# First norm factor behind the projections, bias tables by shifted loads of one line, first weight tile ahead of x

## The diff under test

The norm factor is no longer in the input of the first products. `x_high` and `x_low` are made from x times gain, as x lands; the factor is a property of a token, so it is multiplied in afterwards: for q and k when VectorE (instead of ScalarE) takes the product out of PSUM (`take_products`), for v when the turned values are copied, as a scale per partition (`rstd_col`, three copies per value tile in the place of two), and for the forget logits on VectorE. The squares and their sums move behind tiles 0 and 1 in TensorE's order. The bias line is stored to DRAM once (25 KB), and the tables are loaded from it by 5 DMAs whose partition p starts p values further, so the window attention's queries are written and read back in reversed order (`backwards`). The condition vector is loaded as one row, and TensorE spreads it over the partitions. The small inputs move from ACT's queue to POOL's, the first two w_ada tiles wait until x has landed, and SP issues weight tile 0 ahead of x. Cut to its core:

```diff
@@ -192,6 +192,12 @@
+def backwards(a):
+    step, n = a.ap[-1]
+    return bass.AP(a.tensor, a.offset + step * (n - 1), list(a.ap[:-1]) + [[-step, n]])
@@ -279,13 +285,13 @@
+        rstd_col = put("rstd_col", [P, len(TILE_COLS)])
...
-        normed1 = put("normed1", [P, DC, N1], probs_at)
@@ -465,9 +471,10 @@
+            sp.dma_start(ring[:, 0, :], weights[0]).then_inc(landed[0], 16)
...
-            for t in range(RING):
+            for t in range(1, RING):
@@ -486,38 +493,28 @@
-            pool.dma_start(cond[:, :], cond_row.partition_broadcast(P)).then_inc(s["cond_landed"], 16)
+            pool.dma_start(rel_sb[0:BUCKETS, :], rel).then_inc(s["bias_in_landed"], 16)
+            pool.dma_start(consts1[0:BUCKETS, FEW_ROWS:], const1[0:BUCKETS, FEW_ROWS:]).then_inc(s["bias_in_landed"], 16)
+            pool.dma_start(cond[0:1, :], cond_row).then_inc(s["cond_landed"], 16)
+            pool.dma_start(w_f_sb, w_f).then_inc(s["first_landed"], 16)
+            pool.dma_start(bf_sb[0:HEADS, :], b_f).then_inc(s["first_landed"], 16)
+            pool.wait_ge(s["bias_vec_set"], 2)
+            pool.dma_start(bias_line, bias_vec[0:HEADS, :]).then_inc(s["bias_stored"], 16)
+            for q in range(4):
+                pool.wait_ge(x_landed[q], 16)
...
-            pool.wait_ge(s["bias_vec_set"], 2)
-            def rows(section, nk):
-                at, _, _, u0 = section
-                vector = bias_vec[0:HEADS, :]
-                return bass.AP(vector.tensor, vector.offset + at - u0, [vector.ap[0], [-1, P], [1, nk]])
-            def store(table, k0, nk, section):
-                pool.dma_start(table[:, :, k0:k0 + nk], rows(section, nk)).then_inc(s["bias_stored"], 16)
-            store(bias1_rows, 0, P, BIAS_OWN)
-            store(bias1_rows, P, P, BIAS_PREV)
-            store(bias1_rows, 2 * P, META, BIAS_META1)
-            store(bias0_rows, 0, P, BIAS_OWN)
-            store(bias0_rows, P, META, BIAS_META0)
+            pool.wait_ge(s["bias_stored"], 16)
+            for table, k0, nk, at in ((bias1, 0, P, BIAS_OWN[0]), (bias1, P, P, BIAS_PREV[0]), (bias1, 2 * P, META, BIAS_META1[0]),
+                                      (bias0, 0, P, BIAS_OWN[0]), (bias0, P, META, BIAS_META0[0])):
+                shifted = bass.AP(bias_line.tensor, bias_line.offset + at, [[1, P], [N_BIAS, HEADS], [1, nk]])
+                pool.dma_start(table[:, :, k0:k0 + nk], shifted).then_inc(s["bias_tables_landed"], 16)
...
-            fetch_modulation(2)
-            fetch_modulation(3)
-            pool.wait_ge(s["bias_stored"], 16 * 5)
-            for table, stored in ((bias1, bias1_rows), (bias0, bias0_rows)):
-                pool.dma_start(table[:, :, :], stored.rearrange("h q k -> q h k")).then_inc(s["bias_tables_landed"], 16)
-            for j in range(4, N_ADA):
+            for j in range(2, N_ADA):
@@ -564,10 +561,9 @@
-            act.dma_start(w_f_sb, w_f).then_inc(s["first_landed"], 16)
-            act.dma_start(bf_sb[0:HEADS, :], b_f).then_inc(s["first_landed"], 16)
-            act.dma_start(rel_sb[0:BUCKETS, :], rel).then_inc(s["first_landed"], 16)
-            act.dma_start(consts1[0:BUCKETS, FEW_ROWS:], const1[0:BUCKETS, FEW_ROWS:]).then_inc(s["first_landed"], 16)
+            act.wait_ge(s["cond_landed"], 16)
+            nc.scalar.activation(cond[0:1, :], cond[0:1, :], ACT.Silu).then_inc(s["cond_row_set"], 1)
+            log_exp_tables()
@@ -608,16 +604,20 @@
-            act.wait_ge(s["cond_landed"], 16)
-            nc.scalar.activation(cond[:, :], cond[:, :], ACT.Silu).then_inc(s["cond_set"], 1)
...
+            high_to(1)
+            act.wait_ge(s["vec_landed"], 16)
...
+                for c in (2 * q, 2 * q + 1):
+                    ins = nc.scalar.activation(x_high[:, c, :], resid[:, c, :], ACT.Identity, scale=vcols("pre_mix")[:, c:c + 1])
+                ins.then_inc(s["x_high_set"], 1)
+            for q in range(4):
+                if q % 2 == 0:
+                    high_to(2 + q // 2)
...
-            log_exp_tables()
+            high_to(4)
...
-            high_to(1)
-            x_highs(normed1, N1, 0)
@@ -630,12 +630,9 @@
-                n = qk1_cols(j)
-                evacuate(T_QK1 + j, qk[:, j, 0:n], bank[(R_QK1 + j) % 4][:, 0:n], scale=DH ** -0.5 if n == N2 else 1.0)
+                high_to(T_QK1 + j + 1 + LEAD)
...
-                    act.wait_ge(s["forget_done"], 1)
-                    nc.scalar.activation(f_work[0:HEADS, 0, :], bank[6][0:HEADS, 0:N1], ACT.Copy).then_inc(s["forget_taken"], 1)
@@ -646,11 +643,13 @@
+            act.wait_ge(s["rstd_turned"], 1)
...
-                nc.scalar.activation(v_nat[:, 0:2, j * P:(j + 1) * P], b[:, 0:2, :], ACT.Copy)
-                nc.scalar.activation(v_nat[0:META, 2, j * P:(j + 1) * P], b[0:META, 2, :], ACT.Copy).then_inc(s["proj_evacuated"], 1)
+                for t, (_, n) in enumerate(TILE_COLS):
+                    ins = nc.scalar.activation(v_nat[0:n, t, j * P:(j + 1) * P], b[0:n, t, :], ACT.Copy, scale=rstd_col[0:n, t:t + 1])
+                ins.then_inc(s["proj_evacuated"], 1)
@@ -841,8 +840,10 @@
-                if r >= 4:
-                    pe.wait_ge(s["proj_evacuated"], r - 3)
+                if r >= 4 + N_QK1:
+                    pe.wait_ge(s["proj_evacuated"], r - 3 - N_QK1)
+                elif r >= 4:
+                    pe.wait_ge(s["products_taken"], r - 3)
@@ -868,20 +869,25 @@
-            for q in range(4):
-                sum_paired(q, N1)
-            squared[0] += 4
-            pe.wait_ge(s["first_landed"], 16 * 4)
+            pe.wait_ge(s["bias_in_landed"], 16 * 2)
...
+            pe.wait_ge(s["cond_row_set"], 1)
+            for half in range(2):
+                ins = nc.tensor.matmul(bank[2 + half][:, :], ones[0:1, :], cond[0:1, 512 * half:512 * (half + 1)], start=True, stop=True)
+            ins.then_inc(s["cond_spread"], 1)
+            pe.wait_ge(s["cond_set"], 2)
...
+                    for q in range(4):
+                        sum_paired(q, N1)
+                    squared[0] += 4
+                    pe.wait_ge(s["forget_weights_set"], 1)
...
-                        ins = nc.tensor.matmul(bank[6][0:HEADS, 0:N1], w_f_sb[:, c, :], normed1[:, c, :], start=(c == 0), stop=(c == DC - 1))
+                        ins = nc.tensor.matmul(bank[6][0:HEADS, 0:N1], w_f_sb[:, c, :], resid[:, c, :], start=(c == 0), stop=(c == DC - 1))
@@ -898,11 +904,12 @@
-            pe.wait_ge(s["forget_taken"], 1)
...
+            for t, (c0, n) in enumerate(TILE_COLS):
+                ins = nc.tensor.transpose(bank[4][0:n, 2 * HEADS + t:2 * HEADS + t + 1], rstd[0:1, c0:c0 + n], ident[0:1, 0:1])
@@ -924,7 +931,7 @@
-                    lhs, rhs = ((qk[rows, c, q0:q0 + P], qk[rows, 4, k0:k0 + nk]) if kind == 0
+                    lhs, rhs = ((qk[rows, c, P - q0:2 * P - q0], qk[rows, 4, k0:k0 + nk]) if kind == 0
@@ -1261,33 +1269,58 @@
-                        dve.wait_ge(s["cond_set"], 1)
+                        dve.wait_ge(s["cond_set"], 2)
...
-            for q in range(4):
-                dve.wait_ge(s["squared"], q + 1)
-                nc.vector.tensor_tensor(squares[:, 2 * q, :], squares[:, 2 * q, :], squares[:, 2 * q + 1, :], ALU.add).then_inc(s["squares_added"], 1)
-            dve.wait_ge(s["vec_landed"], 16)
-            dve.wait_ge(s["rstd_set"], 1)
-            layer_input(0, "pre_mix", resid, normed1, N1)
-            dve.wait_ge(s["first_landed"], 16 * 4)
...
-            low_to(2 * LEAD - 1)
+            dve.wait_ge(s["cond_spread"], 1)
+            for half in range(2):
+                nc.vector.tensor_copy(cond[:, 512 * half:512 * (half + 1)], bank[2 + half][:, :]).then_inc(s["cond_set"], 1)
+            low_to(1)
+            dve.wait_ge(s["vec_landed"], 16)
+            for q in range(4):
+                dve.wait_ge(s["x_high_set"], q + 1)
+                for c in pair(q):
+                    ins = nc.vector.scalar_tensor_tensor(out=x_low[:, c, :], in0=resid[:, c, :], scalar=vcols("pre_mix")[:, c:c + 1],
+                                                         in1=x_high[:, c, :].bitcast(F32), op0=ALU.mult, op1=ALU.subtract)
+                ins.then_inc(s["x_low_set"], 1)
+            for q in range(4):
+                if q % 2 == 0:
+                    low_to(2 + q // 2)
+                dve.wait_ge(s["squared"], q + 1)
+                nc.vector.tensor_tensor(squares[:, 2 * q, :], squares[:, 2 * q, :], squares[:, 2 * q + 1, :], ALU.add).then_inc(s["squares_added"], 1)
+            dve.wait_ge(s["first_landed"], 16 * 2)
+            nc.vector.tensor_tensor(w_f_sb[:, :, :], w_f_sb[:, :, :], vcols("pre_mix").unsqueeze(2).broadcast_to([P, DC, HEADS]),
+                                    ALU.mult).then_inc(s["forget_weights_set"], 1)
+            low_to(4)
+            def take_products(t):
+                for j in range(taken[0], min(t, N_QK1)):
+                    n = qk1_cols(j)
+                    dve.wait_ge(s["tile_used"], j + 1)
```

(45 more changed lines are left out.)

12 lines of the change are left out of this document (6 added, 6 removed).

## What the kernel has to compute

```
h    = concat(meta, x)                       # 272 x 1024
hn   = h * rsqrt(mean(h*h) + eps) * gain     # "pre_mix" norm: one factor per token, one gain per feature
proj = hn @ w_in                             # q, k, v of two attentions, and the forget logits
o_a  = sliding window attention with a relative position bias (32 buckets x 8 heads) and sinks
o_b  = forgetting attention: logit[t, s] += sum of log sigmoid(f_j), s < j <= t
h    = h + norm(concat(o_a, o_b) @ w_out);  h = h + norm(swiglu(norm(h)))
```

## Baseline

| | |
|---|---|
| time, median of 3 runs | 612.24 us (605.97 to 652.51) |
| profiled execution, its time | 611.21 us |
| its span on the slowest core (core 3) | 609.4 us |
| spans of the 8 cores | 595.4 to 609.4 us |
| TensorE busy | 477.2 us (78%) |
| VectorE, ScalarE, POOL busy | 339.8, 209.5, 107.1 us |
| DMA | 134.72 MB, mean 221 GB/s |

### Its profile

One profiled execution on the slowest core, in us unless ns is written; L12 is line 12 of the kernel. 1 busy time (PEld: TensorE's weight loads), 2 busy tenths in 40 slices (PEclk: granted clock), 3 DMA queues, 4 the chain that ended last, 5 costly groups with the idle time before them and its releaser, 6 DMA issues.

```text
span 609.4 us, 8300 instructions; the slowest of 8 cores (595.4 to 609.4 us)
## 1 busy us (share of the span) xinstructions
PE 477.2 (78%) x3331; PEld 371.7 (61%) x3331; DVE 339.8 (56%) x691; ACT 209.5 (34%) x385; POOL 107.1 (18%) x140
## 2 busy tenths in 40 slices
PE   6891059989998999999998999979988500365495
PEld 2681059866894999999998999847634300010022
DVE  1840046897545677788786665695323607983302
ACT  3630104288654554454454444452321001000000
POOL 1210011100000011111110110210000660775810
PEclk9696559999999999999998999999979755689988
DMA  8899987720481489899998898797613695899990
GB/s 241 278 68 105 138 295 241 237 90 2 162 228 50 143 264 305 298 295 318 289 303 270 270 269 272 230 323 204 233 58 151 222 262 205 240 312 330 306 307 29
DMA packets 38054, 134.72 MB, mean 221 GB/s; under 512 B 4928, under 2 KB 5312, under 8 KB 37856
## 3 DMA queue, kind: packets, MB, share of 16 engines
q0 software_dynamic: 19616, 71.43, 41.1%
q1 hardware_dynamic: 18000, 62.35, 33.1%
q10 hardware_dynamic: 400, 0.42, 0.3%
HBM read 132.33 MB, written 1.84 MB: 220 GB/s over the span
## 4 chain that ended last, share of the span: by engine, by line
PE 56%; DMA 17%; DVE 12%; POOL 5%; another core or an unknown queue 5%; issue 3%; ACT 3%; SPq 0%; DVEq 0%; POOLq 0%
PE psum L860 10%; PE psum L862 10%; PE psum L861 10%; DMA ada_slots<-w_ada 9%; DMA v_rows<-down_experts,expert 5%; PE psum L1010 4%; PE psum L1009 4%; PE psum L1011 3%; POOL v_rows L534 3%; PE psum L1042 3%; PE psum L955 2%; DMA resid<-x_t 2%; PE psum L1203 2%; POOL u_rows L534 2%
## 5 line engine op out<-in xcount | busy, mean ns | idle before, releaser
L860 PE MATMUL psum<-x_high,w_high 128*128 128x256 f32 (+1 forms) x592 | 171.3, 289 | 40.3 <-DVE ring_low L1236 34.4
L862 PE MATMUL psum<-x_high,ring_low 128*128 128x256 f32 (+1 forms) x592 | 169.2, 286 | 0.0
L861 PE MATMUL psum<-x_low,w_high 128*128 128x256 f32 (+1 forms) x592 | 169.2, 286 | 0.0
L860 PEld LDWEIGHTS psum<-x_high,w_high 128*128 128x128 f32 x592 | 114.0, 193 | 46.4 <-issue 43.2
L1236 DVE TENSOR_TENSOR ring_low<-ring,w_high 128x1024 fp32r<-128x1024 f32 x96 | 116.4, 1220 | 35.4 <-ACT w_high L595 35.4
L595 ACT ACTIVATE w_high<-ring 128x1024 fp32r<-128x1024 f32 x96 | 101.1, 1055 | 74.5 <-DMA ring<-weights 27.2
L862 PEld LDWEIGHTS psum<-x_high,ring_low 128*128 128x128 f32 x592 | 114.2, 193 | 0.0
L861 PEld LDWEIGHTS psum<-x_low,w_high 128*128 128x128 f32 x592 | 113.7, 192 | 0.1
L1203 PE MATMUL psum<-v_rows,weighted 128*32 128x512 f32 x128 | 52.2, 698 | 63.1 <-issue 48.1
L1267 DVE CUSTOM_DVE_ANT_0 ada_slots<-ada_slots,cond 128x1024 f32<-128x1024 f32 x48 | 58.5, 1220 | 64.9 <-DMA ada_slots<-w_ada 64.9
L1203 PEld LDWEIGHTS psum<-v_rows,weighted 128*32 128x32 f32 x128 | 10.9, 120 | 103.9 <-issue 81.0
(11 more groups left out here) (237 smaller groups left out, 493.7 us busy)
## 6 DMA issues: line engine op xcount, KB each, us to landing
ring<-weights SPq DMA_DIRECT2D x110, 512.0 KB, 5.9
ada_slots<-w_ada POOLq DMA_DIRECT2D x48, 512.0 KB, 6.4
late<-weights POOLq DMA_DIRECT2D x12, 512.0 KB, 10.9
ring<-weights_q SPq DMA_DIRECT2D x8, 384.0 KB, 4.0
bias_rows<-bias_vec POOLq DMA_DIRECT2D x3, 512.0 KB, 28.0
small_sb<-small POOLq DMA_DIRECT2D x1, 1536.0 KB, 10.1
resid<-x_t SPq DMA_DIRECT2D x4, 272.0 KB, 6.3
bias<-bias_rows POOLq DMA_DIRECT2D x1, 1088.0 KB, 8.6
```

The costliest lines, as they stand in the source:

```text
L860: nc.tensor.matmul(b[:, 0:n], cut_cols(high, c), xh, start=(c == 0), stop=False)
L861: nc.tensor.matmul(b[:, 0:n], cut_cols(high, c), xl, start=False, stop=False)
L862: ins = nc.tensor.matmul(b[:, 0:n], cut_cols(low, c), xh, start=False, stop=(c == DC - 1))
```

## Timing with the edit

New time over old: 0.9438, so faster.

The changed kernel takes **576.26 us** (median of 6 runs) where the kernel before takes 611.57 in the same runs: a ratio of 0.9438, 95% interval 0.9393 to 0.9482. The forecast was 572.7, range 563 to 592. The profiled execution took 574.59 us; its slowest core is core 7, which had been core 3.

What follows compares the result with a forecast made beforehand. Bound by TensorE's 34.4 us hole, its queues starved by row-by-row bias stores. 34.4 + 2.4 + 4.7 - 2.0 - 1.0 = 38.5 us gained, so 611.2 - 38.5 = 572.7 us; range 563 to 592.

Steps and rivals of the forecast that it cites:

- The hole: TensorE's 34.4 us idle from 48.6 to 83.0 us, waiting for `ring_low`, goes, with 2 us to spare.
- The price of a load: Five shifted bias loads, 5120 rows: 44 ns of one engine per row, 14.1 us of all engines.
- The start: First weight product at 16.8 us (15.0 to 18.5) instead of 21.52: gain 4.7 us (3.0 to 6.5).
- The restart: Behind the hole, 25 products at clock 0.50 no longer run slow without a hole: 2.4 us gained.
- The sums: Eight passes of the sums of squares move behind tile 1 in TensorE's run: cost 2.0 us (1.7 to 3.4).
- The values: One more ScalarE copy for each of 5 value tiles, and three tiny transposes: cost 1.0 us (0.5 to 1.5).
- Reversed runs: Window queries written reversed by 4 products and 4 copies: cost taken as 0, upper end 1.7 us.
- Loads as dear as stores: Rival on the shifted bias loads: 115 ns per row, time 601.8 us; chance 0.08.
- dear short rows: Rival: only the 64-byte bias rows cost 115 ns, the others 44, mean 72: 582.4 us; chance 0.06.
- one stretch of memory read over and over: Rival, slower than before: reads of one 25 KB stretch served one after the other; 626.5 us at 170 ns; chance 0.05.
- VectorE's pace: Rival: VectorE paces query and key tiles if reading PSUM with a second operand took 2 us: 584; chance 0.04.
- the signs that I named: Profile after: no TensorE wait over 3 us before scores, VectorE's w_ada wait under 10, weight tiles 8 to 10 not late.

Runs made afterwards that it cites:

- the wide store: Kernel before, with the same 5120 bias-table rows stored as zeros from a tile on 128 partitions, queries outermost: 577.30 us in two runs, ratio 0.9487.

## Looking back

### Why the prediction held, and where it missed

*The hole.* It went for the reason given: of TensorE's wait for `ring_low`, 33 to 34 us on each core before, 0 is left on six cores, 1.5 and 3.6 us on two. That the stores were the cause and not VectorE's order was argued from late weight tiles and is now shown, more sharply than I had put it.

*The price of a load.* I took 44 ns per row of bounds from 17 to 115; measured 29. With it w_ada tile 2 should have landed before 41 us, and it landed at 44.1. One part of that is that the loads were issued at 19.9 and not at 16. The store of the line took 6.0 us to land, where the sum had 3.5 from the ready line to the loads.

*The request of w_ada tile 2* has no term in the sum, which only counts what DMA has to move ahead of it. POOL asks for tile 2 once VectorE has used tile 0. In the changed kernel this use stands behind the first two products that are multiplied with `rstd`, and `rstd` stands behind the sums that were moved behind tile 1. On every core the request comes 6.05 us after `rstd` starts (26.84 and 32.89 in the chain above), at a mean of 36.4 us where it was 32.9 before, although the first product comes 1.7 earlier. So "`rstd` is ready some 1.5 us later: nothing" holds for the banks and not for this tile. It is asked for at 32.9 and lands 11.2 us later, and the 2 us to spare are gone on the two cores that start first. With the inputs on ACT's queue the request moves along with the start (mean 31.0), and all eight cores meet the landing.

*The start* is the term of the sum that was mis-sized most: 4.7 us gained by the sum, 1.7 in the mean of the cores, and six of eight cores start outside my 15.0 to 18.5. I put TensorE's first bias product at the end of its fillers (8.4 us) and gave the constants' landing on a queue that they had not used before no term at all. They landed at 10.3 to 13.3, 3.4 us later in the mean, of 3.9 that the first product (20.7) is later than 16.8. Moving them to ACT's queue returns the start to 15.0. In the account of the timeline these 3 us are most of the 3.6 missing in the median. They would not all have come back with a start at 16.8, though: of the 5.7 us that ACT's queue gained, 2.9 were left at the scores. (The terms of the start add up to 16.9 and not 16.8, and the late ends of all terms to 578.0 and not 577.5.)

*The restart.* Gained as said on seven cores; core 2, after its wait of 3.6 us, has the clock at 0.50 again from 48 to 50 us. The low clock behind the first product was also shorter on core 7 (17.7 to 20.4 us, where core 3 had 21.5 to 27), which the sum had left alone; other cores have it for up to 6 us as before.

*The sums* in TensorE's run: 1.99 us on core 7, 2.0 predicted. *The products on VectorE* take 0.41 to 0.43 and are hidden; TensorE never waits for `products_taken`. *The values*: ScalarE's 15 copies take 3.86 us (2.2 before); from the scores to the attention's end the mean core takes 39.5 us instead of 38.8, so 0.7 for 1.0. *Reversed runs* cost nothing: the reversed products take 0.41 like the others.

*The rivals.* Loads as dear as stores, dear short rows, and one stretch of memory read over and over are refuted by 29 ns; VectorE's pace by its products of 0.4 us, for which TensorE never waits. The argument against the first rival, that only the store had 8 source partitions, was the right one, but it was an argument; the wide store shows it, as far as partitions and outermost dimension go together. Of the signs that I named, one wait of TensorE is over 3 us (3.6), and weight tiles come up to 3.6 us late to ScalarE on two cores; the other waits are as said.

### What to carry to other kernels

Before removing a wait that the chain names, look at whether other queues were late in the same stretch; if they were, the order isn't the fault, and the transfer that holds the engines is. A store from a few partitions should be priced by its source and not by bytes: try it from all partitions first, and much of a redesign may be unnecessary. Ask of each late transfer not only what stands ahead of it but also when it is asked for, and whether the change moves that. And an edit that takes a long chain away from the start needs a landing time for each small input that remains, on the queue that it is moved to.

### What the runs showed that was not expected

5120 rows cost 110 to 115 ns of engine time each from 8 partitions, with or without a 4-byte shift, and 20 ns from 128. While the 8 partitions are stored, SP's queue has 19.3% of the engines. 327 KB on 32 partitions landed 4.5 to 5.7 us after issue from ACT's queue and 8.2 to 11.3 from POOL's, where it was issued 1.3 us later. A first product 10 us earlier was worth less than 1 us at the scores, as small products had moved behind it (6.5 us on core 0) and waits had come in.
